# Levels 1 to 4 of a blockwise triangular inversion on four 32x32 tiles of TensorE instead of two of 64x64

## The chip, the cores and the metric

The kernel runs on one core of a Trainium2 chip. The metric is the device time of one execution in microseconds (us), the median over several. All data is float32; a MATMUL with float32 operands leaves two records in the trace, each with its own weight load.

## The reference, cut to what matters

One layer of a hybrid encoder over two sequences, 512 and 1024 tokens, with 16 meta tokens ahead of each. Half of the channels go through an RWKV-7 scan in both directions (8 heads of 64), the others through attention; an output projection and a SwiGLU network follow. The change lies in the scan, which the reference states one token at a time:

```python
def _wkv_step(S, xs):
    r_t, w_t, k_t, v_t, kk_t, a_t = xs
    sa = jnp.einsum('zbhvk,zbhk->zbhv', S, -kk_t)
    S = (S * w_t[..., None, :]
         + sa[..., :, None] * (kk_t * a_t)[..., None, :]
         + v_t[..., :, None] * k_t[..., None, :])
    o = jnp.einsum('zbhvk,zbhk->zbhv', S, r_t)
    return S, o
```

## The kernel before

The kernel runs its stages one after the other: `project`, `columns`, `qkv`, `attend`, `scan`, `mixout`, `ffn`. `scan` takes the tokens in chunks of 64 (`CHUNK`), so that the recurrence inside a chunk becomes the inverse of a unit triangular 64x64 matrix for each head and direction.

A unit `u` is a tile of 128 tokens in one direction `s` (`s = u % 2`); there are 25, the first for the meta tokens. Its two chunks `c` lie in the two halves of the 128 partitions, its 8 heads `h` side by side in the free dimension, 64 columns each. `half(c)` is a half of the partitions (or 64 columns), `quarter(c, x)` the 32 partitions `x` of chunk `c`, `part(h, x)` the 32 columns `x` of head `h`.

The inverse is built by doubling, six levels `l` (`LEVELS`); after level `l` the blocks of 2^(l+1) tokens are right. `G` holds the triangular matrix, `XT` the inverse so far, `X` the same transposed in blocks of 32x32 (so that levels 0 to 4, whose blocks are at most 32 wide, need no more). Level 0 is a predicated copy (`first`) and the transpose (`x0`). Then each level takes four steps:

- `y1` to `y5` on TensorE: `lb = G' X`, into the bank of PSUM tile `lb` that belongs to direction `s`
- `mask1` to `mask5` on VectorE: `Y = lb * level_mask`, the blocks of one parity only
- `t1` to `t5` on TensorE: `lb = Y' XT`, into the same bank
- `add1` to `add5` on VectorE: `XT += lb`, the blocks of the other parity, and for levels 1 to 4 the transpose of `XT` into `X`

Levels 1 to 4 multiply 64x64 blocks, one matmul for each head and chunk: 16 in each y (line 1810) and t (line 1826). Level 5 joins the two halves of a chunk and uses 32x32 tiles, also 16 (lines 1805, 1821), with the array position given by hand.

Every engine runs its own list in an order written out by hand: `PREP`, `LEVEL` and `BACK` give each step a due time in units of one period, and `scan_order()` sorts all units' steps by it. So three stages of different units interleave: preparation of `u + 1` (`logits`, `cum`, `bonus`, `turn0`, `turn1`, `turnbn`, `gram0`, `gram1` on TensorE; `lift`, `tB`, `tC`, `tK`, `tR`, `mask00` to `mask11`, `first0`, `first1` on VectorE; exponentials of the decay on ScalarE), the levels of `u` and `u - 1`, and the way back of `u - 1` and `u - 2` (`drive`, `carry0/1`, `solve0/1`, `state0/1`, `emit` on TensorE; `U1_0/1` and `U0/1` on ScalarE; `H0/1` on VectorE and GpSimd). In the middle of the scan one period of TensorE is, in this order: y4, state0, y1 (of the next unit), bonus, t4, turn0, turn1, carry1, t1, y5, solve1, turnbn, gram0, y2, gram1, state1, t2, emit, t5, logits, y3, drive, carry0, t3, solve0, cum. VectorE's is: mask4, tB, H0, tC, mask1, add4, tK, tR, add1, mask00, mask5, mask2, mask01, mask10, mask11, add2, first0, H1, first1, mask3, x0, add5, add3, lift. An engine that comes to a step whose input isn't there waits, and everything behind it in its list waits too.

Steps that the prediction speaks of, with their lines: cum 1758, bonus 1764, turn0/1 1777, gram0/1 1786, solve 1844, emit 1889; tB 1655, tC 1660, mask00 1667, the level masks 1691, H 1716, the transposes 1706; the decay's second exponential (`Wd`) 1570, `U1` 1604. turn0 transposes what tB and tC write. gram1 writes a bank of the three-bank PSUM ring `pb` that mask00 empties. solve0 multiplies `XT` with `U1`, which ScalarE writes from what carry0 leaves in PSUM.

Before the first step VectorE, TensorE and GpSimd wait for the ten constants' loads and for GpSimd's memsets (`made`).

Of the kernel before, what the change touches and what calls it, by code (L numbers as in the profile page):

```python
# [35 lines left out]
RH = RW // HEAD  # L36
# [1201 lines left out]
LEVELS = 6  # L1238
# [50 lines left out]
def scan(nc, d):  # L1289


    with ExitStack() as ctx:
        sb, ps, sem = alloc(ctx, nc)
# [28 lines left out]
        G = sb("sc_G", [P, RING, 2, RH, P])  # L1322
        XT = sb("sc_XT", [P, RING, RW])
        X = sb("sc_X", [P, 2, RW])
        Y = sb("sc_Y", [P, 2, LEVELS - 1, RW])
# [3 lines left out]
        out = sb("sc_out", [P, RING, RW + RH])  # L1329
        pb = ps("sc_pb", [P, 3, 512])  # L1330
        lb = ps("sc_lb", [P, 2, 512])
# [4 lines left out]
        zeroed = sem("sc_zeroed")  # L1336
        made = sem("sc_made")
        kb_ok = sem("sc_kb_ok")
        meta_loaded = sem("sc_meta_loaded")
        in_loaded = [sem("sc_in0"), sem("sc_in1")]  # L1340
        v_loaded = [sem(f"sc_v{x}") for x in range(RING)]
# [31 lines left out]
        half = lambda c: slice(c * CHUNK, (c + 1) * CHUNK)  # L1373
        quarter = lambda c, x: slice(c * CHUNK + x * QUARTER, c * CHUNK + (x + 1) * QUARTER)
        part = lambda h, x: slice(h * CHUNK + x * QUARTER, h * CHUNK + (x + 1) * QUARTER)
# [4 lines left out]
        def blocks(ap, l, parity):  # L1380

            return ap.rearrange("p (n x i) -> p n x i", x=2, i=1 << l)[:, :, parity, :]
# [48 lines left out]
        with nc.Block() as block:  # L1431
# [205 lines left out]
            def _(dve):  # L1637
                dve.wait_ge(const_loaded, 16 * 10)
                dve.wait_ge(made, 3)
                nc.vector.tensor_scalar(k_b[:, :], k_a[:, :], -1.0, 2.0, ALU.mult, ALU.add).then_inc(kb_ok, 1)  # L1640

                def prep(un, name):
                    u, s, x = un.u, un.s, un.par
# [36 lines left out]
                def level(un, name):  # L1680
                    u, s = un.u, un.s
                    done = 5 * (u // 2)
                    if name == "x0":
                        dve.wait_ge(first_ok, 2 * u + 2)
                        nc.vector.transpose(X[:, s, :], XT[:, un.ring, :]).then_inc(x_ok[s], 1)
                    elif name[:4] == "mask":
                        l = int(name[4])
                        dve.wait_ge(y_full[s], done + l)
                        mask = blocks(level_mask[:, s, l, :], l, s)
                        n = CHUNK >> (l + 1)  # L1690
                        nc.vector.tensor_tensor(blocks(Y[:, s, l - 1, :], l, s).rearrange("p (h n) i -> p h n i", h=RH),
                                                blocks(lb[:, s, :], l, s).rearrange("p (h n) i -> p h n i", h=RH),
                                                mask.unsqueeze(1).broadcast_to([P, RH, n, 1 << l]), ALU.mult).then_inc(y_ok[s], 1)
                    elif name[:3] == "add":
                        l = int(name[3])
                        dve.wait_ge(t_full[s], done + l)
                        to = blocks(XT[:, un.ring, :], l, 1 - s)
                        if l == LEVELS - 1:
                            rows = level_mask[:, 1 - s, l, (1 - s) * QUARTER:(1 - s) * QUARTER + 1]
                            nc.vector.scalar_tensor_tensor(out=to, in0=blocks(lb[:, s, :], l, 1 - s), scalar=rows, in1=to,  # L1700
                                                           op0=ALU.mult, op1=ALU.add).then_inc(t_ok[s], 1)
                        else:
                            nc.vector.tensor_tensor(to, blocks(lb[:, s, :], l, 1 - s), to, ALU.add).then_inc(t_ok[s], 1)
                        if l < LEVELS - 1:
                            dve.wait_ge(t_ok[s], done + l)
                            nc.vector.transpose(X[:, s, :], XT[:, un.ring, :]).then_inc(x_ok[s], 1)  # L1706
# [23 lines left out]
            def _(pe):  # L1730
                pe.wait_ge(const_loaded, 16 * 10)
                pe.wait_ge(made, 3)

                def claim(un, name):
                    n = un.slot(name)
# [55 lines left out]
                def level(un, name):  # L1791
                    u, s = un.u, un.s
                    done = 5 * (u // 2)
                    if name[0] == "y":
                        l = int(name[1])
                        if l == 1:
                            for x in ("g00", "g01", "g10", "g11"):
                                evicted(pe, un, x)
                        pe.wait_ge(x_ok[s], done + l)
                        wait(pe, y_ok[s], done + l - 1)  # L1800
                        if l == LEVELS - 1:
                            for h in range(RH):
                                for c in range(2):
                                    own, other = quarter(c, s), quarter(c, 1 - s)
                                    last = nc.tensor.matmul(lb[other, s, part(h, s)], G[own, un.ring, c, h, other],
                                                            X[own, s, part(h, s)], start=True, stop=True, tile_position=(own.start, other.start))
                        else:
                            for h in range(RH):
                                for c in range(2):
                                    last = nc.tensor.matmul(lb[half(c), s, half(h)], G[half(c), un.ring, c, h, half(c)],  # L1810
                                                            X[half(c), s, half(h)], start=True, stop=True)
                        last.then_inc(y_full[s], 1)
                    if name[0] == "t":
                        l = int(name[1])
                        pe.wait_ge(y_ok[s], done + l)
                        wait(pe, t_ok[s], done + l - 1)
                        if l == LEVELS - 1:
                            for h in range(RH):
                                for c in range(2):
                                    own, other = quarter(c, s), quarter(c, 1 - s)  # L1820
                                    last = nc.tensor.matmul(lb[own, s, part(h, 1 - s)], Y[other, s, l - 1, part(h, s)],
                                                            XT[other, un.ring, part(h, 1 - s)], start=True, stop=True, tile_position=(other.start, own.start))
                        else:
                            for h in range(RH):
                                for c in range(2):
                                    last = nc.tensor.matmul(lb[half(c), s, half(h)], Y[half(c), s, l - 1, half(h)],
                                                            XT[half(c), un.ring, half(h)], start=True, stop=True)
                        last.then_inc(t_full[s], 1)

                def drive(un):  # L1830
# [999 lines left out]
```

## Time and profile before

| | |
|---|---|
| median of 3 executions | 2933.49 us (2928.56 to 2938.35) |
| span of the profiled execution | 2933.0 us |
| TensorE busy over the span | 2612.0 us, 89% |
| VectorE, ScalarE, GpSimd busy | 48%, 27%, 33% |
| scan in the timeline | about 925 to 1555 us |
| TensorE's granted clock, mean | 0.950 of 2.4 GHz |

The profile is of one execution. An engine counts as busy from the start of an instruction to its end; matmuls overlap in the array, so one burst of them is shown with a start and a length, and the next burst can start before it ends. A burst's step is the time from its start to the next burst's.

### The profile page before, as it was taken

Reading aid. Unit: us, or ns where it says so; the run is one execution under the profiler, and the core shown is the slowest. Engines: PE = TensorE matmul, PEld = TensorE weight load, DVE = VectorE, ACT = ScalarE, POOL = GpSimd, SP = SyncE. Lnnn points to the kernel's source line nnn. Section 1 sums busy time; section 2 is a strip of 40 time slices with the busy share of each in tenths; the row PEclk is TensorE's granted clock in tenths of the full one; section 3 lists DMA queues with packets and bytes.
Section 4 is the critical chain, followed back from the end, with each engine's and each line's share of the span. In section 5 each row is a group of like instructions: output and inputs, shape, how many; then the busy total and the mean of one; then the engine's idle time right before and its main releaser. Section 6 shows DMA issues by size and latency. Waiting matters only on the chain. (4 is left out here: it accounts for less than half of the span.)

```text
span 2933.0 us, 56483 instructions
## 1 busy us (share of the span) xinstructions
PE 2612.0 (89%) x23399; PEld 2244.2 (77%) x23399; DVE 1393.2 (48%) x2263; ACT 805.5 (27%) x1412; POOL 979.9 (33%) x604
## 2 busy tenths in 40 slices
PE   2499969599996899999992996999999999999996
PEld 1488858455553799999981776999999989999996
DVE  5335435446554676766743972323232452323235
ACT  2212111244433344444432112122221221222211
POOL 3205205445664122222213763323222242322221
PEclk9999989789997899999995997999999999999998
DMA  4222231200002122222205426222222213221211
GB/s 148 72 73 66 88 89 49 67 19 22 8 12 52 48 59 69 61 63 58 59 21 177 147 105 209 67 63 59 68 60 59 70 52 107 63 66 57 62 38 43
DMA packets 210810, 203.48 MB, mean 69 GB/s; under 512 B 16982, under 2 KB 174678, under 8 KB 210618
## 3 DMA queue, kind: packets, MB, share of 16 engines
q1 hardware_dynamic: 210618, 200.67, 22.3%
q8 instruction: 150, 2.46, 0.3%
q14 instruction: 42, 0.34, 0.0%
HBM read 153.45 MB, written 47.18 MB: 68 GB/s over the span
## 5 line engine op out<-in xcount | busy, mean ns | idle before, releaser
L2392 POOL TENSOR_TENSOR ff_w_lo<-ff_w,ff_w_hi 128x1024 fp32r<-128x1024 f32 x132 | 317.5, 2430 | 734.3 <-ACT ff_w_hi L2447 540.1
L2664 PE MATMUL ff_gu<-ff_x_hi,ff_w_hi 128*128 128x384 f32 x1408 | 473.4, 336 | 7.9 <-DVE ff_x_lo L2536 7.9
L2664 PE MATMUL ff_gu<-ff_x_hi,ff_w_lo 128*128 128x384 f32 x1408 | 472.8, 336 | 0.0
L2664 PE MATMUL ff_gu<-ff_x_lo,ff_w_hi 128*128 128x384 f32 x1408 | 472.6, 336 | 0.0
L2545 DVE SCALAR_TENSOR_TENSOR ff_th<-ff_th,ff_gu 128x384 f32<-128x384 f32 x88 | 48.8, 554 | 557.4 <-ACT ff_th L2459 557.4
L2664 PEld LDWEIGHTS ff_gu<-ff_x_hi,ff_w_hi 128*128 128x128 f32 x1408 | 266.2, 189 | 9.4 <-DVE ff_x_lo L2536 8.5
L2664 PEld LDWEIGHTS ff_gu<-ff_x_hi,ff_w_lo 128*128 128x128 f32 x1408 | 266.1, 189 | 0.9
L2664 PEld LDWEIGHTS ff_gu<-ff_x_lo,ff_w_hi 128*128 128x128 f32 x1408 | 266.1, 189 | 0.0
L2558 DVE TENSOR_TENSOR ff_y<-ff_dn,ff_y 128x512 f32<-128x512 f32 x264 | 179.0, 689 | 121.3 <-PE ff_dn L2675 121.1
L2675 PE MATMUL ff_dn<-ff_w_hi,ff_a_hi 128*128 128x512 f32 x528 | 207.1, 392 | 6.8 <-DVE ff_y L2558 6.8
L2675 PE MATMUL ff_dn<-ff_w_hi,ff_a_lo 128*128 128x512 f32 x528 | 206.9, 392 | 0.0
L2675 PE MATMUL ff_dn<-ff_w_lo,ff_a_hi 128*128 128x512 f32 x528 | 206.8, 392 | 0.0
L917 POOL TENSOR_TENSOR at_acc<-at_prob,at_acc 128x512 f32<-128x512 f32 x129 | 165.1, 1280 | 78.8 <-ACT at_prob L976 70.1
L1043 DVE TENSOR_REDUCE at_top<-at_S 128x1 f32<-128x348 f32 (+1 forms) x256 | 122.8, 491 | 137.3 <-PE at_S L1149 137.3
L2459 ACT ACTIVATE ff_th<-ff_gu 128x384 f32<-128x384 f32 x88 | 43.4, 493 | 492.7 <-PE ff_gu L2664 492.7
L1531 POOL TENSOR_TENSOR sc_H<-sc_H,sc_WC 128x512 f32<-128x512 f32 x44 | 60.9, 1385 | 348.7 <-DVE sc_H L1716 348.7
L547 PE MATMUL co_mm<-h_hi,co_w_hi 128*128 128x512 f32 x312 | 133.7, 428 | 13.3 <-POOL co_w_lo L402 13.3
L547 PE MATMUL co_mm<-h_lo,co_w_hi 128*128 128x512 f32 x312 | 132.7, 425 | 0.0
L547 PE MATMUL co_mm<-h_hi,co_w_lo 128*128 128x512 f32 x312 | 132.6, 425 | 0.0
L976 ACT ACTIVATE at_prob<-at_ST 128x512 f32<-128x512 f32 x160 | 92.6, 595 | 126.9 <-PE at_ST L1172 125.9
L2675 PEld LDWEIGHTS ff_dn<-ff_w_hi,ff_a_hi 128*128 128x128 f32 x528 | 99.6, 189 | 28.5 <-issue 8.0
L1810 PE MATMUL sc_lb<-sc_X,sc_G 64*64 64x64 f32 x3200 | 115.2, 222 | 2.1 <-DVE sc_X L1706 2.1
(278 smaller groups left out, 5284.8 us busy)
## 6 DMA issues: line engine op xcount, KB each, us to landing
ff_w<-in_w_ffn_in SPq DMA_DIRECT2D x88, 512.0 KB, 4.9
ff_w<-in_w_ffn_out SPq DMA_DIRECT2D x44, 512.0 KB, 3.6
sc_x<-scratch_chT SPq DMA_DIRECT2D x72, 256.0 KB, 3.3
pj_x<-in_x SPq DMA_DIRECT2D x13, 512.0 KB, 3.6
co_w<-in_w_in SPq DMA_DIRECT2D x13, 512.0 KB, 5.8
scratch_chT<-co_sh SPq DMA_DIRECT2D x8, 785.0 KB, 4.4
scratch_scan<-sc_out SPq DMA_DIRECT2D x24, 260.0 KB, 2.6
mo_sc<-scratch_scan SPq DMA_DIRECT2D x24, 260.0 KB, 3.0
```

Of the source, the lines that this page charges most:

```text
L547: last = nc.tensor.matmul(mm[:, g, :], w[:, m % 2, k, :], x[:, k, g * 512:(g + 1) * 512], start=(j == 0), stop=(j == len(parts) - 1))
L917: nc.gpsimd.tensor_tensor(acc[:, u % 2, h, :], prob[:, h, (tile0(u) + i - 1) % ROOM, :], prob_meta[:, u % 2, h, :] if i == 1 else acc[:, u ...
L976: nc.scalar.activation(prob[:, h, n % ROOM, :], ST[:, h, :], ACT.Exp, scale=SCALE).then_inc(exp_done, 1)
L1043: nc.vector.tensor_reduce(top[:, s % 2, c // len(starts), c % len(starts):c % len(starts) + 1], S[:, n % 2, 0:unit_keys(s)[2]], AX.X, ALU. ...
L1531: nc.gpsimd.tensor_tensor(H[:, s], H[:, s], w, ALU.mult).then_inc(h_ok[s], 1)
L1810: last = nc.tensor.matmul(lb[half(c), s, half(h)], G[half(c), un.ring, c, h, half(c)], X[half(c), s, half(h)], start=True, stop=True)
L2392: nc.gpsimd.tensor_tensor(w_lo[:, q, x, :], w[:, q, x, :], w_hi[:, q, x, :].bitcast(F32), ALU.subtract).then_inc(done, 1)
L2459: nc.scalar.activation(th[:, :], gu[:, g, 0, 0:GRP], ACT.Tanh, scale=0.5).then_inc(th_done, 1)
L2545: v = step.inc(nc.vector.scalar_tensor_tensor(out=th[:, :], in0=th[:, :], scalar=1.0, in1=gu[:, g, 0, 0:GRP], op0=ALU.add, op1=ALU.mult))
L2558: nc.vector.tensor_tensor(y[:, t, c], dn[:, n % 4, :], y[:, t, c], ALU.add).then_inc(y_added, 1)
L2664: last = nc.tensor.matmul(gu[:, g, m, 0:GRP], ww[:, q, m, k * P:(k + 1) * P], xx[:, k, g * GRP:(g + 1) * GRP], start=(j == 0), stop=(j == ...
L2675: last = nc.tensor.matmul(dn[:, n % 4, :], aa[:, q, t * P:(t + 1) * P], ww[:, q, 2, c], start=(j == 0), stop=(j == len(parts) - 1))
```

## The change

Levels 1 to 4 of y and t multiply the four diagonal 32x32 blocks of the 128 partitions, each on a tile of the array of its own (row and column position `own.start`), instead of the two diagonal 64x64 blocks. Per operation there are 32 matmuls of 32 rows, 32 columns and 32 moving columns instead of 16 of 64, 64 and 64. The 32x32 blocks beside the diagonal inside each 64x64 block of `lb` are no longer written by these levels. So that mask and add, whose shapes stay, read zeros there, VectorE clears both banks of `lb` once at the start (two memsets, waited for by VectorE and TensorE), and level 5 writes its products into the diagonal blocks: y5 into the columns of the other half, t5 into its own, and mask5 and add5 read them there.

```diff
@@ -1336,6 +1336,7 @@
         zeroed = sem("sc_zeroed")
         made = sem("sc_made")
         kb_ok = sem("sc_kb_ok")
+        lb_zeroed = sem("sc_lb_zeroed")
         meta_loaded = sem("sc_meta_loaded")
         in_loaded = [sem("sc_in0"), sem("sc_in1")]
         v_loaded = [sem(f"sc_v{x}") for x in range(RING)]
@@ -1638,6 +1639,9 @@
                 dve.wait_ge(const_loaded, 16 * 10)
                 dve.wait_ge(made, 3)
                 nc.vector.tensor_scalar(k_b[:, :], k_a[:, :], -1.0, 2.0, ALU.mult, ALU.add).then_inc(kb_ok, 1)
+                for s in range(2):
+                    nc.vector.memset(lb[:, s, :], 0.0).then_inc(lb_zeroed, 1)
+                dve.wait_ge(lb_zeroed, 2)
 
                 def prep(un, name):
                     u, s, x = un.u, un.s, un.par
@@ -1688,8 +1692,9 @@
                         dve.wait_ge(y_full[s], done + l)
                         mask = blocks(level_mask[:, s, l, :], l, s)
                         n = CHUNK >> (l + 1)
+                        at = 1 - s if l == LEVELS - 1 else s
                         nc.vector.tensor_tensor(blocks(Y[:, s, l - 1, :], l, s).rearrange("p (h n) i -> p h n i", h=RH),
-                                                blocks(lb[:, s, :], l, s).rearrange("p (h n) i -> p h n i", h=RH),
+                                                blocks(lb[:, s, :], l, at).rearrange("p (h n) i -> p h n i", h=RH),
                                                 mask.unsqueeze(1).broadcast_to([P, RH, n, 1 << l]), ALU.mult).then_inc(y_ok[s], 1)
                     elif name[:3] == "add":
                         l = int(name[3])
@@ -1697,7 +1702,7 @@
                         to = blocks(XT[:, un.ring, :], l, 1 - s)
                         if l == LEVELS - 1:
                             rows = level_mask[:, 1 - s, l, (1 - s) * QUARTER:(1 - s) * QUARTER + 1]
-                            nc.vector.scalar_tensor_tensor(out=to, in0=blocks(lb[:, s, :], l, 1 - s), scalar=rows, in1=to,
+                            nc.vector.scalar_tensor_tensor(out=to, in0=blocks(lb[:, s, :], l, s), scalar=rows, in1=to,
                                                            op0=ALU.mult, op1=ALU.add).then_inc(t_ok[s], 1)
                         else:
                             nc.vector.tensor_tensor(to, blocks(lb[:, s, :], l, 1 - s), to, ALU.add).then_inc(t_ok[s], 1)
@@ -1730,6 +1735,7 @@
             def _(pe):
                 pe.wait_ge(const_loaded, 16 * 10)
                 pe.wait_ge(made, 3)
+                pe.wait_ge(lb_zeroed, 2)
 
                 def claim(un, name):
                     n = un.slot(name)
@@ -1802,13 +1808,15 @@
                             for h in range(RH):
                                 for c in range(2):
                                     own, other = quarter(c, s), quarter(c, 1 - s)
-                                    last = nc.tensor.matmul(lb[other, s, part(h, s)], G[own, un.ring, c, h, other],
+                                    last = nc.tensor.matmul(lb[other, s, part(h, 1 - s)], G[own, un.ring, c, h, other],
                                                             X[own, s, part(h, s)], start=True, stop=True, tile_position=(own.start, other.start))
                         else:
                             for h in range(RH):
                                 for c in range(2):
-                                    last = nc.tensor.matmul(lb[half(c), s, half(h)], G[half(c), un.ring, c, h, half(c)],
-                                                            X[half(c), s, half(h)], start=True, stop=True)
+                                    for x in range(2):
+                                        own = quarter(c, x)
+                                        last = nc.tensor.matmul(lb[own, s, part(h, x)], G[own, un.ring, c, h, own],
+                                                                X[own, s, part(h, x)], start=True, stop=True, tile_position=(own.start, own.start))
                         last.then_inc(y_full[s], 1)
                     if name[0] == "t":
                         l = int(name[1])
@@ -1818,13 +1826,15 @@
                             for h in range(RH):
                                 for c in range(2):
                                     own, other = quarter(c, s), quarter(c, 1 - s)
-                                    last = nc.tensor.matmul(lb[own, s, part(h, 1 - s)], Y[other, s, l - 1, part(h, s)],
+                                    last = nc.tensor.matmul(lb[own, s, part(h, s)], Y[other, s, l - 1, part(h, s)],
                                                             XT[other, un.ring, part(h, 1 - s)], start=True, stop=True, tile_position=(other.start, own.start))
                         else:
                             for h in range(RH):
                                 for c in range(2):
-                                    last = nc.tensor.matmul(lb[half(c), s, half(h)], Y[half(c), s, l - 1, half(h)],
-                                                            XT[half(c), un.ring, half(h)], start=True, stop=True)
+                                    for x in range(2):
+                                        own = quarter(c, x)
+                                        last = nc.tensor.matmul(lb[own, s, part(h, x)], Y[own, s, l - 1, part(h, x)],
+                                                                XT[own, un.ring, part(h, x)], start=True, stop=True, tile_position=(own.start, own.start))
                         last.then_inc(t_full[s], 1)
 
                 def drive(un):
```

## Rows read from the trace of the kernel before

**Rows 1.** The profile's page, first line.
```profile
span 2933.0 us, 56483 instructions
```

**Rows 2.** Windows: length, then busy PE, PEld, DVE, ACT, POOL (records), PEclk, DMA.
```profile
995.00:1004.00 9.00, 6.13 (x96) 5.42 (x96) 1.69 (x4) 2.64 (x6) 0.03 (x1) 0.50 0.00 0
...
1031.94:1487.97 456.03, 456.03 (x10592) 417.36 (x10588) 315.94 (x596) 207.91 (x440) 106.15 (x80) 1.00 0.21 61
...
1505.00:1530.00 25.00, 21.51 (x590) 19.55 (x586) 10.56 (x22) 6.78 (x13) 3.13 (x3) 1.00 0.04 14
...
1200.23:1223.09 22.86, 22.86 (x534) 20.93 (x532) 15.39 (x30) 10.45 (x22) 4.09 (x3) 1.00 0.22 62
```

**Rows 3.** The tile lb: ns min/median/max, first and last start, rows*columns, moving shape.
```profile
L1810 PE MATMUL sc_lb<-sc_X,sc_G x3200: 218/218/366, 961.0 to 1521.3; 64*64 64x64 f32 x189
...
L1805 PE MATMUL sc_lb<-sc_X,sc_G x800: 191/191/212, 982.5 to 1525.8; 32*32 32x32 f32 x160
```

**Rows 4.** Timeline of TensorE: start us, length us, line, records.
```profile
1204.33 1.03 PE L1826 MATMUL sc_lb<-sc_XT,sc_Y 64*64 64x64 f32 x28
...
1205.87 1.16 PE L1758 MATMUL sc_pb<-sc_tri,sc_tw 128*128 128x128 f32 x8
1206.96 1.15 PE L1810 MATMUL sc_lb<-sc_X,sc_G 64*64 64x64 f32 x32
...
1210.09 1.15 PE L1826 MATMUL sc_lb<-sc_XT,sc_Y 64*64 64x64 f32 x32
1211.17 1.09 PE L1777 MATMUL sc_pb<-sc_ident,sc_BCT 128*128 128x128 f32 x8
...
1214.16 0.69 PE L1805 MATMUL sc_lb<-sc_X,sc_G 32*32 32x32 f32 x32
1214.78 0.68 PE L1844 MATMUL sc_st<-sc_U,sc_XT 64*64 64x64 f32 x16
...
1215.65 1.16 PE L1786 MATMUL sc_pb<-sc_KRT,sc_BCT 64*128 64x128 f32 x16
...
1219.53 0.97 PE L1826 MATMUL sc_lb<-sc_XT,sc_Y 64*64 64x64 f32 x26
...
1220.40 0.22 PE L1889 MATMUL sc_co<-sc_UV,sc_G 64*64 64x64 f32 x1
1220.40 0.22 PE L1826 MATMUL sc_lb<-sc_XT,sc_Y 64*64 64x64 f32 x1
...
1221.37 0.69 PE L1821 MATMUL sc_lb<-sc_XT,sc_Y 32*32 32x32 f32 x32
```

**Rows 5.** Timeline of TensorE, window 1209.73 to 1209.76 us only.
```profile
1209.73 0.32 PE L1764 MATMUL sc_pb<-sc_rkd,sc_r_k 128*32 128x128 f32 x4
```

**Rows 6.** Timeline of VectorE, the same period.
```profile
1205.98 0.71 DVE L1706 STREAM_TRANSPOSE sc_X<-sc_XT 128x512 f32<-128x512 f32 x1
...
1208.16 0.43 DVE L1691 TENSOR_TENSOR sc_Y<-sc_lb,sc_level_mask 128x256 f32<-128x256 f32 x1 [0.89 <-PE sc_lb L1810]
1208.50 0.68 DVE L1655 TENSOR_TENSOR sc_BCT<-sc_lift,sc_Wi 128x512 f32<-128x512 f32 x1
1209.10 0.85 DVE L1716 TENSOR_TENSOR sc_H<-sc_st,sc_H 64x256 f32<-64x256 f32 x2
1209.98 0.69 DVE L1660 TENSOR_TENSOR sc_BCT<-sc_kd,sc_Wi 128x512 f32<-128x512 f32 x1
...
1216.85 0.69 DVE L1667 TENSOR_TENSOR sc_G<-sc_pb,sc_gram_mask 128x512 f32<-128x512 f32 x1 [1.40 <-PE sc_pb L1786]
```

**Rows 7.** Timeline of ScalarE, the same period.
```profile
1204.43 0.68 ACT L1604 ACTIVATE sc_U<-sc_co,sc_rate 64x512 f32<-64x512 f32 x1 [0.85 <-PE sc_co L1870]
...
1207.56 0.59 ACT L1570 ACTIVATE sc_Wd<-sc_pb 128x512 f32<-128x512 f32 x1
```

**Rows 8.** Timeline of VectorE at the start of the scan.
```profile
934.28 0.17 DVE L1640 TENSOR_SCALAR sc_k_b<-sc_k_a 128x4 f32<-128x4 f32 x1 [12.38 <-POOL sc_Y L1498]
```

**Rows 9.** Timeline of TensorE at the start of the scan.
```profile
938.25 1.19 PE L1747 MATMUL sc_pb<-sc_up,sc_lo 33*128 33x512 f32 x1 [20.48 <-DMA sc_UV<-scratch_rkv]
```

## The prediction

> **What bounds the kernel now.** I read the windows first, for where TensorE sets the pace. From the third period of the scan to its last full one, 1031.94 to 1487.97 us, TensorE is busy for all 456.03 us at granted clock 1.00 [rows 2]. That is 20 periods of 22.80 us, each bringing one unit a step on; the one that I walk runs from 1200.23 to 1223.09 us, 22.86 us, with VectorE busy 15.39 us and ScalarE 10.45 us [rows 2]. Whatever leaves TensorE's queue there shortens the scan until another wait ends last. The view by tile, read next, gives the forms: the line of y leaves 3200 records in 64x64 tiles, and that of t as many (25 units, 4 levels, 32 records, two for each of the 16 float32 matmuls), and level 5 already runs 32x32 tiles, 191 ns a record where the larger take 218 [rows 3]. The timeline of TensorE gives the price of a whole operation as the step from its start to the next start; those of VectorE and ScalarE show how late each result comes that TensorE waits for.
>
> **The price of one operation.** A y or t of levels 1 to 4 is a step of 1.08 us (t4: 1210.09 to 1211.17) [rows 4]. Its burst lasts 1.15 us; without the last record's 0.22 us, 0.93 us are 15 intervals of 62 ns, since two tiles on separate quarters of the array share 32 records. Level 5's y has the same 32 records on two tiles of 32x32: step 0.62 us (1214.16 to 1214.78), burst 0.69 us, (0.69 - 0.19) / 15 = 33 ns an interval [rows 3, 4]. So a tile takes its next record after a time that goes with the tile's edge, and the two tiles go side by side. The new operation has 64 records: 32 matmuls on four tiles, 16 records a tile. If four tiles go side by side as two do, it is again 16 rounds of 33 ns: 0.62 us, and I add 0.01 us for two more starts in the first round: 0.63 us, a gain of 0.45 us.
>
> No row has four tiles on four row quarters. The nearest are two. The bonus product uses four column tiles, and in a window that ends 0.03 us after its first record, four of its 8 are at work [rows 5]. And where emit (other tiles of the same form) follows t2, records of both start within 0.01 us of each other, the two lines in turn [rows 4]: four tiles of 64x64 at work. The bounds of a round of four are therefore 33 ns (all side by side) and 66 ns (two and two); I take 33, nearer to both rows.
>
> **The sum for one period.** Eight operations change. y1 to y4 and t4 stand between bursts of other forms, before as after: 5 x 0.45 = 2.25 us.
> t3 and solve0 now share the 64x64 form and run into each other: 1.54 us for both (1204.33 to 1205.87) [rows 4]. Afterwards their forms differ, so they cost 0.63 + 0.62 (a 32x32 burst of 32 records and solve1's burst of 0.68 us both step by about 0.62): a gain of 0.29. t2 and emit take 1.84 us now (1219.53 to 1221.37), where two separate ones take 2.16 [rows 4]; afterwards 0.63 + 1.08 = 1.71: a gain of 0.13. The other way round, t1 and y5 will have one form: 0.45, and 0.14 for the gap between forms, somewhat under half of the 0.32 that t2 and emit save (bounds 0 and 0.32): 0.59. Together 2.25 + 0.29 + 0.13 + 0.59 = 3.26 us: TensorE's work falls to 19.60 us.
>
> **What becomes late.** VectorE's and ScalarE's work keeps its shapes: mask and add read as many elements as before, zeros among them, and mask5 only reads another half of lb. With less on TensorE between an operation and the result it waits for, I walked the period for each such wait. Three appear.
> First, turn0 waits for tC. The decay's exponentials end at 1208.15 us, 2.28 after cum's start (1205.87) [rows 4, 7]; then come tB, 0.60 to H0, 0.88 to tC, and tC's 0.69 [rows 6]: 4.45, with 0.05 for the semaphore (mask4 starts 0.05 after y4's burst ends at 1208.11) 4.50 us from cum to turn0, if tB starts as soon as the decay is there. Now tB starts later than that, at 1208.50, behind mask4, which waits for y4 [rows 6]; y4's faster end lifts that. turn0 stands 5.30 us behind cum now (1211.17). Three changed operations lie between (y4, y1, t4): 5.30 - 1.35 = 3.95. Wait: 0.55 us. What is queued behind is turn1, carry1 and t1, so the period carries it whole.
> Second, gram1 needs the PSUM bank that mask00 empties. mask00 ends 1217.54, 1.89 behind gram0's start (1215.65); with the semaphore 1.94 [rows 4, 6]. Between them TensorE will have gram0 (burst 1.16, a step of 1.09 since the next burst starts 0.07 before its end, as after y5) and y2 (0.63): 1.72. Wait: 0.22 us.
> Third, solve0 needs U1, which ScalarE ends at 1205.11, 0.78 behind t3's start [rows 4, 7], and t3's 1.08 us covered it; 0.83 with the semaphore against 0.63. Wait: 0.20 us.
> The others keep slack. The shortest now is y4's: its X is transposed by 1206.69 and y4 starts at 1206.96 [rows 4, 6]. From t3's start X comes after 2.36 us now and after 1.91 with t3 0.45 shorter; y4 will start 0.63 + 0.20 + 0.62 + 1.09 = 2.54 us behind it. Sum of waits 0.97 us, so 3.26 - 0.97 = 2.29 us a period: 20.5 us, VectorE 75% busy. Bounds: no wait (3.26), and as much waiting again (1.34).
>
> **The rest.** 20 periods give 46 us. Of 200 changed operations 160 lie in them; the 40 at both ends are 18 us of TensorE at most. There TensorE already waits (21.51 of 25 us busy from 1505 to 1530 us [rows 2]), but the chain from y to add is itself the wait, and it shortens. I take 11 of the 18, bounds 6 and 18. The two new memsets on VectorE (lb, 128x512 each) are put at nothing: VectorE's first instruction of the scan is at 934.28 us [rows 8], and TensorE, which will wait for them, waits for a load until 938.25 anyway [rows 9]. Without that cover they cost 1.4 us once, at 0.69 each like tC's 128x512 [rows 6]. The program's 6400 further records (and their weight loads) are counted in the 0.63.
> Sum: 46 + 11 = 57 us. The profiled span is 2933.0 us [rows 1], half a us from the median of the runs, 2933.49, so nothing has to be put around it: 2876 us.
>
> **The rivals.**
> A. No new wait, because VectorE's order leaves room that I don't see: 20 x 3.26 + 14 = 79 us, 2854 us. Against it: each wait is a difference of rows. 0.12.
> B. A round of four takes longer than a round of two, halfway to 66 ns: 49 ns, 0.87 us an operation. A period gains 5 x 0.21 + 0.35 (t1) + 0.05 (t3) - 0.11 (t2) = 1.34 us, and the waits vanish with it: 27 + 6 = 33 us, 2900 us. For it: no row has this form. 0.11.
> C, on the other side: records of 32x32 go two and two, so that the price goes by the record, not by the round. An operation is 0.62 + 16 x 0.033 = 1.15 us. A period grows by 5 x 0.07 - 0.07 (t1) + 0.23 (t3) + 0.39 (t2) = 0.90 us, the ends by 3: 2933 + 18 + 3 = 2954 us. It decides from a round of 60 ns on, where the eight operations cost what they do now. Against it stand the two rows with four tiles at once. 0.06. The Trainium skill has the rule for this rival, on its page TensorEngine Tiling (Array Packing), section Instruction Overhead: each matmul carries about 60 cycles, one of 1 column takes as long as one of 60, and no tiling factor is to be taken out of a dimension that is already small. By that rule, with one matmul after the other, 64 records would be an estimated 64 x 25 ns = 1.6 us an operation, and slower. The trace doesn't bear it out in this form: 32 records of 32 columns fit in a step of 0.62 us, 19 ns each.
> D. Four row quarters cannot write one PSUM bank together: 64 x 33 ns, about 2.2 us an operation, so 8 x 2.2 - 0.14 against 8.16 us a period: 9.3 x 20 + 45 = 231 us, 3164 us. Against it: now two row tiles write one bank (lb of one direction) side by side. 0.02. The same page says so in Gotcha 1: PSUM Pressure, that different row tiles cannot access one bank simultaneously; the rounds of 62 ns for two tiles speak against it here.
> E. The new idle time costs the clock. It stood at 0.50 from 995 to 1004 us, with TensorE busy 6.13 of 9 us [rows 2]; a fall as long costs some 5 us, and 11 of them eat the gain: about 2930 us. Against it: 1505 to 1530 us ran at 1.00 with 86% busy, and I expect 95%. 0.04.
> That TensorE isn't the pace at all, and nothing moves: 0.01, for it is busy throughout.
>
> **How the numbers follow.** The forecast, 2865 to 2890 us, has 0.64. With A, B and half of E it is faster: 0.89. Within 0.3% (9 us, about what a measurement here can tell from none): 0.03, from E and the last. Slower: 0.08, from C and D. The range 2854 to 2905 holds the forecast and most of A and B.
>
> **What would show it.** In the new profile: y and t of levels 1 to 4 as 64 records in a burst of about 0.70 us; periods of 20.5 us; waits of TensorE before turn0, gram1 and solve0 of 0.55, 0.22 and 0.20 us; t2 and emit apart; clock still 1.00. A burst of over 0.95 us is B or C, other waits of over 0.3 us break the walk, and a clock below 1.00 in the periods is E.

## The result: 3% slower, and the profile after

The changed kernel takes 3020.74 us (median of 4 executions, 3007.28 to 3033.75) where the kernel before took 2933.32 beside it: a ratio of 1.030, 95% interval 1.027 to 1.033, so 87 us slower where 57 us faster were forecast. The profiled execution has a span of 3028.8 us.

Where the time came in is read from one operation that occurs once for each unit. The rows by line of the bonus product, before and then after, give the start of its first and of its last record:

```profile
L1764 PE MATMUL sc_pb<-sc_rkd,sc_r_k x200: 272/297/423, 946.0 to 1483.7; 128*32 128x128 f32 x100
```
```profile
L1770 PE MATMUL sc_pb<-sc_rkd,sc_r_k x200: 272/297/421, 946.0 to 1570.2; 128*32 128x128 f32 x100
```

From the first unit's bonus to the 25th's it was 537.7 us and is 624.2: 86.5 us more, of the 95.8 us between the two profiled spans, in 24 periods that grew from a mean of 22.4 to 26.0 us. The windows over these two stretches (before, then after; columns as in [rows 2]) say what the time is made of:

```profile
946.00:1483.70 537.70, 527.22 (x11928) 480.07 (x11928) 369.25 (x689) 236.82 (x505) 116.31 (x88) 0.97 0.21 60
```
```profile
946.00:1570.20 624.20, 539.50 (x17816) 479.28 (x17816) 368.62 (x688) 237.72 (x505) 116.51 (x88) 0.87 0.19 53
```

TensorE stands idle for 84.7 us in place of 10.5: 74 us more. It is also busy 12 us longer, with less to do: the granted clock is 0.87 in place of 0.97, so some 2 x 0.13 x 624 = 162 us ran at 1.2 GHz where 32 did. If TensorE was busy in the 130 us more, they lost it 65 us of work, and the shorter operations saved about 65 - 12 = 53 (the clock's two digits leave some 6 us open). VectorE, ScalarE and GpSimd have the same work as before.

The view of waits over the same stretch of after (us in total, times, longest) names the idle time:

```profile
PE sc_lb L1836 <- issue: 36.1, 31, 2.3
PE sc_lb L1818 <- issue: 15.0, 18, 1.8
PE sc_lb L1829 <- issue: 4.3, 5, 1.4
...
PE sc_pb L1792 <- DVE sc_G L1671: 3.1, 13, 0.8
```

The first two lines are t and y in the new form, the third is t5. "issue" means that TensorE waited for nothing that the profile shows. All lines with that label hold 70 us; in the same view of before they hold 1.1. (2.4 of the 70 stand ahead of turn0, where the label also covers a wait for data, as the first experiment shows.) The timeline of TensorE after, in one period, answers to [rows 4]:

```profile
1200.02 0.53 PE L1836 MATMUL sc_lb<-sc_XT,sc_Y 32*32 32x32 f32 x19 [2.24 <-issue]
1200.48 1.97 PE L1783 MATMUL sc_pb<-sc_ident,sc_BCT 128*128 128x128 f32 x8
...
1203.63 0.75 PE L1836 MATMUL sc_lb<-sc_XT,sc_Y 32*32 32x32 f32 x64
1204.24 0.69 PE L1811 MATMUL sc_lb<-sc_X,sc_G 32*32 32x32 f32 x32
1204.87 0.68 PE L1854 MATMUL sc_st<-sc_U,sc_XT 64*64 64x64 f32 x16
...
1207.77 1.16 PE L1792 MATMUL sc_pb<-sc_KRT,sc_BCT 64*128 64x128 f32 x16 [0.19 <-DVE sc_G L1671]
...
1209.53 0.75 PE L1836 MATMUL sc_lb<-sc_XT,sc_Y 32*32 32x32 f32 x64
1210.21 1.15 PE L1899 MATMUL sc_co<-sc_UV,sc_G 64*64 64x64 f32 x32
1211.29 0.56 PE L1829 MATMUL sc_lb<-sc_XT,sc_Y 32*32 32x32 f32 x22
1212.67 0.37 PE L1829 MATMUL sc_lb<-sc_XT,sc_Y 32*32 32x32 f32 x10 [0.82 <-issue]
...
1217.76 0.75 PE L1836 MATMUL sc_lb<-sc_XT,sc_Y 32*32 32x32 f32 x64
1218.61 0.68 PE L1854 MATMUL sc_st<-sc_U,sc_XT 64*64 64x64 f32 x16
...
1222.80 0.31 PE L1836 MATMUL sc_lb<-sc_XT,sc_Y 32*32 32x32 f32 x13
1224.97 0.64 PE L1836 MATMUL sc_lb<-sc_XT,sc_Y 32*32 32x32 f32 x51 [1.86 <-issue]
1225.54 1.09 PE L1783 MATMUL sc_pb<-sc_ident,sc_BCT 128*128 128x128 f32 x8
1226.47 1.06 PE L1880 MATMUL sc_co<-sc_H,sc_KRT 128*128 128x128 f32 x8
1227.45 0.70 PE L1836 MATMUL sc_lb<-sc_XT,sc_Y 32*32 32x32 f32 x59
1228.55 0.25 PE L1836 MATMUL sc_lb<-sc_XT,sc_Y 32*32 32x32 f32 x5 [0.40 <-issue]
```

Three things are to be seen. The new form does what was forecast: 64 records in a burst of 0.75 us, a step of 0.68 (1209.53 to 1210.21). The pauses fall inside bursts, after 13 records of 64, or 59, or 22 of 32: no data is missing there, since the first records of the same operation have run. And they stand at distances that can be counted: from 1224.97 to 1228.55 there are 51 + 8 + 8 + 59 = 126 records, each with its weight load, and the waits of three operations: some 256 instructions. Over TensorE's whole list in the trace (weight loads, matmul records and waits, numbered in order of time) this is exact: in all 59 places between 1000 and 1480 us where over 0.35 us pass between two starts inside an operation, the later one has the same number modulo 256.

The page of the profile has a row on where instructions come from. Its first line and the row of the queue that carries them (packets, MB, share), before and after:

```profile
span 2933.0 us, 56483 instructions
...
q8 instruction: 150, 2.46, 0.3%
```
```profile
span 3028.8 us, 69286 instructions
...
q8 instruction: 200, 3.28, 0.5%
```

The trace holds each packet's time, and the four pauses shown, which end at 1200.02, 1212.67, 1224.97 and 1228.55 us, do so 1.2 to 1.4 us after a packet of this queue has landed. 12,803 more instructions took 50 more packets: 256 instructions to a packet. The Trainium skill has this on its page Runtime: NRT & Kernel Launch, section Instruction fetch mechanics: instructions come in blocks of 256, fetched by a DMA queue that the sequencer drives ahead of the execution, and the cost of crossing into the next block is mostly hidden. The packets agree with the 256; that the crossing is hidden holds for before, and for after the 70 us speak against it.

### The profile page after: what moved, and what is told of

Same layout as the page of the kernel before. It is cut to its first block and busy times, and to the rows that moved or that the text cites. A ratio compares the mean times of both kernels' runs of the same rounds, so it can differ in the third digit from the quotient of the medians.

```text
span 3028.8 us, 69286 instructions
## 1 busy us (share of the span) xinstructions
PE 2631.8 (87%) x29799; PEld 2249.4 (74%) x29799; DVE 1393.9 (46%) x2265; ACT 806.5 (27%) x1412; POOL 979.6 (32%) x604
## 5 line engine op out<-in xcount | busy, mean ns | idle before, releaser
L1836 PE MATMUL sc_lb<-sc_XT,sc_Y 32*32 32x32 f32 x6400 | 88.4, 202 | 39.9 <-issue 39.2
```

Of the source, the lines that this page charges most:

```text
L1836: last = nc.tensor.matmul(lb[own, s, part(h, x)], Y[own, s, l - 1, part(h, x)], XT[own, un.ring, part(h, x)], start=True, stop=True, tile_ ...
```

## The experiments

Two theories stood at the start. S: TensorE's instructions are supplied in blocks of 256, and a block can't be had sooner than some time after the last, so that bursts with many instructions in a microsecond run dry. F: the four-tile form pauses of itself. Below, a block is 256 instructions of TensorE (128 matmul records and their 128 weight loads, or fewer of both where waits stand among them). By the kernel's steps a full period has 531 records before (10592 in the 20 periods of [rows 2]) and 531 + 8 x 32 = 787 after. A period's time is the mean of the 24 from the first bonus to the last, read as above; for before that is 22.4 us, less than the 22.80 of the middle, since the first and last periods are not full.

**The same form with half the instructions.** `e1_half_heads`, on the changed kernel, leaves out the odd heads in y and t of all levels (and sets their part of U to zero):

```diff
-                            for h in range(RH):
+                            for h in range(0, RH, 2):
```

> Left out: levels 1 to 5 for the four odd heads (their part of the inverse stays at level 0) and their part of U (set to zero). Every y and t of levels 1 to 4 keeps its four 32x32 tiles but has 32 records instead of 64, so one period has about 1030 TensorE instructions, as few as before the change (1094). Theory S (supply): TensorE waits for its own instructions, which come in blocks of 256 (16 KB), a block no sooner than some 3.5 us after the one before it; here 256 instructions never take less, so there are no waits of the kind 'issue', the clock stays at 1.00 in the middle of the scan, and a period is 17 to 20 us (TensorE's work 16.8 us and the waits for VectorE that the prediction named), 2840 to 2875 us in all. Theory F (form): bursts on four row quarters stall by themselves, wherever they stand; waits of 0.3 to 2 us remain in about every second burst of each period, and a period stays above 21 us, over 2900 us.

Measured 2869.58 us (one execution), a period of 19.9 us. Its window and its waits of TensorE, 1050 to 1480 us:

```profile
1050.00:1480.00 430.00, 373.20 (x10570) 328.60 (x10570) 331.77 (x621) 212.93 (x449) 106.90 (x81) 0.98 0.22 63
```
```profile
PE sc_pb L1783 <- issue: 26.4, 20, 1.3
PE sc_pb L1792 <- DVE sc_G L1671: 9.7, 20, 0.5
PE sc_st L1854 <- ACT sc_U L1605: 9.2, 23, 0.8
```

No burst of y or t pauses, with four tiles in every one. The waits that are left are the three of the prediction, once a period: turn0 1.32 us, gram1 0.48 us, solve0 0.4 us. (turn0's carries the label "issue", but it stands ahead of the operation in each period; the prediction's walk gives 4.50 - (5.30 - 3 x 0.70) = 1.3 us for steps of 0.38.) TensorE is idle for 13% of this window at clock 0.98 (1.00 was expected). S holds; F, as it was put, falls.

**Fewer operations converted.** A list of names says which operations take the new form:

```diff
+FOUR = ("y1", "t1", "y2", "y3", "t3")
...
+                        elif f"y{l}" not in FOUR:
...
```

The branch holds the old 64x64 form, and t has one like it.

`e3_five` has this list, `e4_y_only` has y1 to y4, `e5_y3_t3` has y3 and t3.

> Four tiles for y1, t1, y2, y3 and t3 only; y4, t2 and t4 as before the change. 1414 instructions a period. S: issue waits fall to about 0.5 us a period, at places where 256 instructions pass in less than 3.5 us; a period of some 21.4 us, about 2905 us in all, 2900 to 2920 with a fall of the clock here and there. F: five of eight bursts stall as they do now, so five eighths of the loss of 87 us stay: about 2988 us.

> Four tiles for y1 to y4, the t of levels 1 to 4 as before the change. 1350 instructions a period, but y4 and y1, and y2 with state1, t2 and emit, stand close together. S: issue waits of about 1 us a period, a period of 22.2 us, 2915 to 2930 us. F: half of the loss, about 2977 us.

> Four tiles for y3 and t3 only, which stand between drive and carry0 and apart from other dense bursts. 1222 instructions a period. S: issue waits of at most 0.1 us a period, a period of 22.2 to 22.4 us, 2918 to 2925 us. F: a quarter of the loss, about 2955 us.

Measured, as ratio to before: 1.0025 [1.0009, 1.0041], 1.0010 [0.9999, 1.0021] and 0.9967 [0.9957, 0.9978]. So e5 came as S said, and the view of waits shows no pause in it; e3 and e4 pause for 13 and 12 us of 430, e3 not only in the four-tile form (its waits of TensorE, 1050 to 1480 us; the lines are the four-tile y, emit, and y5 in its old form):

```profile
PE sc_lb L1824 <- issue: 4.0, 9, 0.8
PE sc_co L1910 <- issue: 3.3, 6, 0.7
PE sc_lb L1812 <- issue: 2.9, 2, 1.5
```

e3, at 2941.43 us, missed both forecasts, and e4, at 2935.60, came out above S's. S had the kind right, and its time for a block, some 3.5 us, too small or its rule too simple.

**Does the place in a block matter?** If each block had to last so long by itself, the same operations would cost more where dense stretches fall into one block. `e6_spread` converts 74 of the 200 unit by unit, where a count made beforehand put them into long blocks; `e7_spread_144` and `e8_spread_256` put waits that are already fulfilled ahead of TensorE's first step, which moves everything by 144 places or by a whole block:

```diff
+FOUR = {"t1": (0, 3, 5, 6, 9, ...), "y1": (0, 1, 3, 5, 6, 7, 9, ...), "y3": (2, 3, 4, 5, ...), ...}
...
+                        elif u not in FOUR.get(name, ()):
...
                 pe.wait_ge(lb_zeroed, 2)
+                for _ in range(288):
+                    pe.wait_ge(made, 3)
```

(two such calls make one instruction: TensorE's list in the trace of e7 has 144 waits more than that of e6, 1228 for 1084). e8 has 512 such calls. `e9_fill` puts 64 such waits into each y and t of levels 1 to 4 of the kernel before.

> 74 of the 200 operations are converted to four tiles, unit by unit, each only where the blocks of 256 TensorE instructions (weight loads, matmuls and waits counted) that it falls into still last about 3.9 us or more. S (supply; from the runs so far a new block comes no sooner than 3.7 to 4.1 us after the last): 74 x 0.41 us less the waits and a few us of stalls, 16 to 28 us faster than the kernel before, 2905 to 2917 us, few stalls. R (what costs is the four-tile form or the average number of instructions, wherever they stand): 1330 instructions a period, about the number of the kernel with y1 to y4 alone, so about its time, 2930 to 2940 us.

> The same 74 operations; 144 waits that are already fulfilled stand ahead of TensorE's first step of the scan, where it waits for a load anyway, so that every later instruction stands 144 places further in its block of 256. S: the dense stretches now fall into single blocks; 20 to 36 us slower than the same kernel without them, 2928 to 2950 us, stalls of 0.3 to 1.5 us in bursts. R: within 3 us of the kernel without them.

> The same 74 operations; 256 waits that are already fulfilled, one whole block, so that every later instruction has its old place in a block. S: within 5 us of the kernel without them (2905 to 2917 us), and 20 to 36 us faster than with 144 waits. If the waits themselves cost time, it is slower than with 144.

> The kernel before, 64x64 tiles throughout; each y and t of levels 1 to 4 carries 64 waits that are already fulfilled, four ahead of each matmul, so that a period has 1598 TensorE instructions (the changed kernel 1606) and the same array work as before. S: 6.24 blocks of 3.7 to 4.1 us, a period of 23.1 to 25.6 us, 5 to 55 us slower in all, with pauses of over 0.3 us inside bursts of 64x64 tiles at the start of a block. F (only the four-tile form stalls): periods of 22.8 us. If a wait itself holds TensorE, every one of these eight bursts is longer by the same amount.

Measured: 0.9964 [0.9949, 0.9979], 0.9991 [0.9979, 1.0004], 1.0031 [1.0020, 1.0041], that is 2926.20, 2932.57 and 2944.95 us, and 4153.1 us (one execution) for e9. e6 missed both of its forecasts and lies between them. The bonus rows of e6, e7 and e8 tell the waits' own cost from the rest:

```profile
L1779 PE MATMUL sc_pb<-sc_rkd,sc_r_k x200: 272/297/422, 945.6 to 1480.0; 128*32 128x128 f32 x100
```
```profile
L1781 PE MATMUL sc_pb<-sc_rkd,sc_r_k x200: 269/297/421, 959.0 to 1487.6; 128*32 128x128 f32 x100
```
```profile
L1781 PE MATMUL sc_pb<-sc_rkd,sc_r_k x200: 272/297/422, 970.2 to 1501.6; 128*32 128x128 f32 x100
```

The waits held the first bonus back by 13.4 and 24.6 us, so they were not hidden. From the end of the memsets that TensorE waits for to its first matmul it is 14.4 us in e7 (936.96 to 951.32) and 26.7 in e8 (935.81 to 962.48): some 100 ns a wait. Behind them it is 534.4, 528.6 and 531.4 us to the last bonus. These are single executions, and executions of one of these kernels differ by 13 to 14 us, so the order of the three says nothing; but the 20 to 36 us that S expected of the move by 144 are not there.

This doesn't show that the place in a block is of no account. Numbered as above, TensorE's list shows that the count behind e6 did not hold: from 1050 to 1480 us 31 of its 95 blocks last under 4 us, and 32 of 97 in e7. The move had no clean arrangement to spoil. Nor did a stock of several blocks even dense and thin stretches out: at the start of a block, no packet beyond the block's own had landed in all 106 of e6 and in 107 of 110 of after (1000 to 1480 us). What evens out is a little, between neighbours: blocks as short as 2.8 us occur in e7.

e9 shows nothing of the supply, since its blocks last 430 / 37 = 11.6 us (37 packets from 1050 to 1480 us). Its periods of (2606.0 - 948.4) / 24 = 69.1 us hold 512 waits more and are 46.7 us longer. Not all of this is waits: at clock 0.52 drive lasts 3.68 us for 2.00 before. In the period from 1199.32 to 1271.56 us the eight operations with the waits step by 4.1 to 7.1 us, 46.4 in all with their matmuls, so a wait costs at most 91 ns there. That is the last case of its expectation, though not by the same amount in every burst.

**How many instructions are too many.** The revised theory, S2, was tried on three lists:

```diff
+FOUR = ("y1", "y3")
```

for `e10_y1_y3`, and y1, y2, y3 for `e11_y1_y2_y3`, y1, t1, y3 for `e12_y1_t1_y3`.

> Only y1 and y3 on four tiles, 1216 TensorE instructions a period in place of 1088. S2 (the supply brings blocks of 256 instructions with some stock ahead, so that where a dense stretch stands in its block matters little, and pauses come where the mean time of a block falls below about 4.4 us): the work gives 22.65 - 2 x 0.45 = 21.75 us a period and 4.58 us a block, so no pauses; 15 to 20 us faster than the kernel before, 2915 to 2920 us. F (the form pauses by itself, in proportion to its operations, as y1 to y4 lost what they gained): within 5 us of the kernel before.

> y1, y2 and y3 on four tiles, 1280 instructions a period. The work gives 21.75 - 0.45 + 0.20 (the wait of gram1) = 21.50 us a period, 4.30 us a block. S2: pauses in some blocks, and the clock falls after some; between no change and 15 us faster than the kernel before, and not faster than y1 and y3 alone by more than 3 us. F: within 5 us of the kernel before, like y1 to y4. If neither, so a loss goes with each further operation alone: 5 us faster than with y1 and y3.

> y1, t1 and y3 on four tiles, 1280 instructions a period, as with y1, y2 and y3, but less work: 21.75 - 0.59 = 21.16 us a period, 4.23 us a block. S2: more pauses than with y1, y2, y3, since a block has less time; no faster than 2915 us, and between 2915 and 2935. Work alone (no supply): 25 to 30 us faster than the kernel before, 2904 to 2909 us.

Measured: 0.9956 [0.9943, 0.9970], 0.9973 [0.9961, 0.9984], 0.9953 [0.9938, 0.9968], that is 2920.93, 2924.80 and 2920.99 us. S2 has e11 and e12 inside its ranges, and e10 just outside (2915 to 2920); its further pauses in e12 did not show. F would have had no gain, and a loss with each further operation alone would have made e11 the faster of e10 and e11; work alone would have given e12 25 to 30 us, and it got 12. All runs together (a block's time is 430 us over the packets of queue q8 from 1050 to 1480 us; pauses are the "issue" time of TensorE's waits there):

| kernel | records a period | period, us | us a block | pauses, us | ratio |
|---|---|---|---|---|---|
| before | 531 | 22.4 | 5.38 | 0 | 1 |
| e5, y3 t3 | 595 | 22.1 | 4.73 | 0 | 0.997 |
| e10, y1 y3 | 595 | 21.9 | 4.67 | 0.8 | 0.996 |
| e12, y1 t1 y3 | 627 | 21.9 | 4.39 | 0.9 | 0.995 |
| e11, y1 y2 y3 | 627 | 21.9 | 4.43 | 0.9 | 0.997 |
| e6, spread | 626 | 22.3 | 4.48 | 7.4 | 0.996 |
| e4, y1 to y4 | 659 | 22.4 | 4.34 | 12.3 | 1.001 |
| e3, five | 691 | 22.6 | 4.17 | 13.4 | 1.003 |
| after, all eight | 787 | 26.0 | 4.26 | 50.6 | 1.030 |

The period falls to 21.9 us and then rises again; none of these kernels gets under 4.17 us a block, however little work it has. The pauses are a lower bound: a delay shorter than a record counts as busy. In e10, t4 in its old form steps by 1.24 us (1205.36 to 1206.60) where before it stepped by 1.08, with no idle time, and a block begins inside it.

**The supply by itself.** `e13_long` takes e10 and does three operations over and over, with nothing between that could wait for data:

```diff
+AGAIN = {("y5", 8): 40, ("y1", 14): 20, ("y2", 18): 40}
...
+                        for _ in range(AGAIN.get((name, u), 1)):
```

> The kernel with y1 and y3 on four tiles; three operations of single units are done over and over, in one unbroken run of 2560 TensorE instructions (ten blocks of 256) each, with the same result: y5 of unit 8, the kernel's old form of two 32x32 tiles, 40 times; y1 of unit 14, four tiles, 20 times; y2 of unit 18, the old form of two 64x64 tiles, 40 times. By their steps alone (0.62, 0.68, 1.08 us at full clock) these last 24.8, 13.6 and 43.2 us. S2 (256 instructions cannot be had faster than in about 3.4 to 4.1 us, whatever the form): y5 34 to 41 us with a pause in every block, y1 also 34 to 41 us, y2 unbroken, 43 us. F (only the four-tile form pauses): y5 24.8 us unbroken. W (the four-tile form doesn't pause by itself, the pauses came from its neighbours in the period): y1 13.6 us.

Measured 3037.03 us in all (one execution). Its timeline of TensorE, at y5 (two 32x32 tiles), at y1 (four), and at y2 (two of 64x64), and the windows of the three:

```profile
1172.21 2.14 PE L1814 MATMUL sc_lb<-sc_X,sc_G 32*32 32x32 f32 x123
1174.96 3.30 PE L1814 MATMUL sc_lb<-sc_X,sc_G 32*32 32x32 f32 x128 [0.61 <-issue]
1178.98 18.05 PE L1814 MATMUL sc_lb<-sc_X,sc_G 32*32 32x32 f32 x640 [0.72 <-issue]
...
1316.49 1.28 PE L1826 MATMUL sc_lb<-sc_X,sc_G 32*32 32x32 f32 x128 [0.49 <-issue]
1319.96 1.93 PE L1826 MATMUL sc_lb<-sc_X,sc_G 32*32 32x32 f32 x128 [2.19 <-issue]
1323.98 1.93 PE L1826 MATMUL sc_lb<-sc_X,sc_G 32*32 32x32 f32 x128 [2.08 <-issue]
1327.72 1.93 PE L1826 MATMUL sc_lb<-sc_X,sc_G 32*32 32x32 f32 x128 [1.82 <-issue]
...
1349.37 0.58 PE L1826 MATMUL sc_lb<-sc_X,sc_G 32*32 32x32 f32 x26 [1.54 <-issue]
...
1446.91 37.58 PE L1819 MATMUL sc_lb<-sc_X,sc_G 64*64 64x64 f32 x1280
```
```profile
1172.21:1208.10 35.89, 33.91 (x1285) 33.22 (x1281) 1.14 (x2) 0.00 (x0) 0.00 (x0) 0.55 0.11 27
1314.93:1349.88 34.95, 18.30 (x1284) 16.91 (x1280) 1.98 (x4) 0.00 (x0) 1.55 (x1) 0.56 0.02 4
1446.91:1485.00 38.09, 38.09 (x1292) 38.02 (x1292) 1.48 (x4) 0.00 (x0) 0.00 (x0) 1.00 0.05 14
```

This settles it. With four tiles TensorE runs exactly 128 records, pauses, and runs the next 128; from 1316.49 to 1349.37 nine blocks take 32.88 us, 3.65 each (3.47 to 4.02). The old form of y5 pauses too, after 123 and 128 records; then its clock has fallen to 1.2 GHz, a block lasts 18.05 / 5 = 3.61 us, and five run unbroken, where S2 expected a pause in every block. Two tiles of 64x64 need 37.58 / 10 = 3.76 us a block and never pause (38 us in all, where 43 were expected). So the limit is of the supply, not of the form: F and W fall, S2 holds, with 3.65 us a block, but for the stock ahead that it assumed.

The packets of queue q8 show what the 3.65 us are. In each of the nine blocks the next packet starts 1.05 to 1.23 us after the block's first record, is on its way for 0.93 to 1.43 us, and the next block starts 1.25 to 1.60 us after it has landed. The five blocks of 3.47 us have packets of 0.93 to 1.05 us, the two of 3.74 have 1.16 and 1.18, and the two of 4.02 have 1.36 and 1.43.

## Why the prediction was wrong

- The price of an operation was right in its mechanism: four tiles do go side by side. Step 0.68 us measured, 0.63 forecast (burst 0.75 and 0.70). B, C and D are out. The two rules that stood beside C and D, from the Trainium skill's page TensorEngine Tiling (Array Packing), sections Instruction Overhead and Gotcha 1: PSUM Pressure, are not borne out in this form: 64 records of 32 columns fit into 0.75 us, and four row tiles write one bank in it.
- The joins: t2 and emit take 0.68 + 1.08 = 1.76 us (1.71 forecast); t3 and solve0 stand apart. t1 and y5 take 0.61 + 0.63 = 1.24 us where 1.11 were forecast: of the 0.14 for the gap between forms 0.07 was there (t1 steps by 0.61, others by 0.68).
- The waits: gram1's is 0.19 us in the period shown (0.22 forecast), solve0 starts 0.85 us behind t3 (0.83 forecast). turn0's shows in e1 alone; in the changed kernel it mostly stands behind pauses, which give tC the time (2.4 us in all over the 24 periods). The memsets were hidden: they run from 934.48 to 935.51 us, and the first bonus starts at 946.0 as before.
- **The step that failed** is one sentence: "The program's 6400 further records (and their weight loads) are counted in the 0.63." They were counted as time of the array, and as nothing else. They also have to be brought: 787 records are 6.15 blocks a period, which at 3.65 us (e13) is 22.4 us; with some 26 waits a period it is 1600 instructions, 6.25 blocks and 22.8 us, as long as the 22.80 of the middle before. That alone takes the whole forecast gain there (20.5 us), and none of the rivals was about it. Before, a block had 5.38 us, and none in the middle lasted under 4.1, so its trace shows not one such pause there.
- From "no gain" to 3% slower it is the unevenness of the stream and E. Dense bursts run through a block in less than it takes to bring one, hardly more than the next block is brought meanwhile, and so the thin stretches can't win it back (this link is argued from the packets): 4.26 us a block, not 3.65. The kernel's own transfers are not the reason: a packet is on its way for 1.03 us in the changed kernel (median over the run) and 1.00 in the one before. But it starts later, 1.35 us into a block by the median in after (1000 to 1480 us) where it is 1.1 in e13's run. And the clock fell, as E said, only not for the waits that the prediction had: 0.90 from 1050 to 1480 us, where it was 1.00 before. After the pause at 1200.02, turn0's burst lasts 1.97 us; after the one at 1224.97 it lasts 1.09, so not every pause brings a fall. E had 0.04, because its idle time was that of three waits of 0.97 us a period; the idle time measured is 84.7 / 24 = 3.5 us.
- The sum, by the same stretch of 24 periods: work saved about 53 us (3.26 x 24 = 78 forecast; the step of 0.68 in place of 0.63 takes some 9 of the difference, and delays too short to show as idle time are in it too), clock about 65 lost, idle time 74 more. That the clock fell because of the pauses is argued from e1 (13% idle in short, even waits, clock 0.98) and e13 (0.56 in the run with pauses, 1.00 in the one without); no run had the pauses without the fall.

What stays open: what decides how far into a block the next packet starts (0.2 to 3.0 us in after), and what the 1.2 to 1.6 us between its landing and the block's start are spent on.

The version that beats both kernels is y1 and y3 on four tiles, with t1 or without it: 0.4 to 0.5% faster than before, 12 us, about a fifth of what was forecast for all eight.

## What to carry to other kernels

Count an engine's instructions as a resource beside its busy time: a cut of the work into twice as many, half as long, pays only while 256 TensorE instructions (128 float32 records with their weight loads) last longer than what it takes to bring them, 3.65 us here in a steady run, and in a mixed stream with some reserve: pauses were nearly absent at 4.7 us a block, held the gain to 12 us at 4.4, and cost all of it at 4.3. The packets of the instruction queue can be counted over any stretch before anything is changed, so the mean time of a block can be worked out stage by stage. A pause inside a burst whose first records have run, labelled "issue", was neither a data wait nor the array here. Where the limit is near, convert only some of the operations.

## What the runs showed of the hardware that was not expected

- TensorE's instructions came at no more than 256 in 3.65 us over nine blocks (14 ns each), with four 32x32 tiles and, at 3.61, with two; a single block of 128 records ran in 1.28 us once it was there. Hardly ever was more than the next block brought while one ran (in after, no packet beyond a block's own had landed at 107 of 110 block starts), and in no run did a packet start less than 3.2 us after the one before.
- A wait that was already fulfilled cost TensorE about 100 ns where many stood ahead of its first matmul (e7, e8), and at most 91 ns between matmuls (e9). In e9 the clock was 0.52 from 1050 to 1480 us, with TensorE busy 412 of the 430 us.
- Records of one form behind each other cost less than their steps in the period say: 40 times y2 took 37.58 us, 0.94 each, where one among other forms steps by 1.08.
